# State mixing of the first branch: chunks of 64 tokens and a recurrence of four steps over all heads

## What was changed

The state mixing works in chunks of 64 tokens instead of 128: the level 64 of the inversion goes, so do `rhs0`, `s1` and `rhs1`, and all four tiles (8 heads) go through one step together. The part of the right-hand side that needs no state is formed for all chunks at once (`kv`). The recurrence is four steps: `u` (solve in one chunk), `s` (new state), `as` (state into the next chunk's right-hand side and output); `o` adds the last output. Nearly all of these matmuls have 64 rows and 64 columns of the array. `natk` is done for both halves of the tokens, and evictions take two tiles or all four at once. The orders of the three engines are made anew. The diff, cut to its core; of the steps it shows the new lines and leaves out the waits, and the old lines stand in the kernel above:

```diff
+LEVELS = (16, 32)
...
 WORK = [
     ("xs", 0), ("norm", 0), ("lam",), ("lora",), ("up",), ("upg",), ("kkq",), ("kk",), ("kkn",), ("prepa",),
-    ("prepb",), ("rk",), ("bon",), ("blk",), ("sel",), ("natv",), ("sol", 0), ("natk",), ("sol", 1), ("mat", 0,
-    "ab"), ("sol", 2), ("mat", 0, "akb"), ("sol", 3), ("mat", 1, "ab"), ("sol", 4), ("mat", 1, "akb"), ("back",),
-    ("place", 0), ("m1", 0, 16), ("m1", 1, 16), ("dxy", 0, 16), ("dxy", 1, 16), ("m1", 0, 32), ("m1", 1, 32),
-    ("dxy", 0, 32), ("dxy", 1, 32), ("m1", 0, 64), ("m1", 1, 64), ("dxy", 0, 64), ("dxy", 1, 64), ("place", 1),
-    ("rhs0", 0), ("rhs0", 1), ("u0", 0), ("u0", 1), ("s1", 0), ("s1", 1), ("rhs1", 0), ("rhs1", 1), ("u1", 0),
-    ("u1", 1), ("o", 0), ("o", 1), ("mat", 2, "ab"), ("mat", 2, "akb"), ("mat", 3, "ab"), ("mat", 3, "akb"), ("m1",
-    2, 16), ("m1", 3, 16), ("dxy", 2, 16), ("dxy", 3, 16), ("m1", 2, 32), ("m1", 3, 32), ("dxy", 2, 32), ("dxy", 3,
-    32), ("m1", 2, 64), ("m1", 3, 64), ("dxy", 2, 64), ("dxy", 3, 64), ("rhs0", 2), ("rhs0", 3), ("u0", 2), ("u0",
-    3), ("s1", 2), ("s1", 3), ("rhs1", 2), ("rhs1", 3), ("u1", 2), ("u1", 3), ("o", 2), ("o", 3), ("gn1",),
-    ("gn2",), ("bz", 0), ("gn3",), ("bz", 1), ("btri", 0), ("rope", 0), ("bav", 0), ("bz", 2), ("btri", 1),
+    ("prepb",), ("rk",), ("bon",), ("blk",), ("sel",), ("natv",), ("sol", 0), ("natk", 0), ("sol", 1),
+    ("mat", 0, "ab"), ("mat", 1, "ab"), ("sol", 2), ("mat", 0, "akb"), ("sol", 3), ("mat", 1, "akb"), ("sol", 4),
+    ("back",), ("place",), ("natk", 1), ("m1", 0, 16), ("m1", 1, 16), ("dxy", 0, 16), ("dxy", 1, 16), ("m1", 0, 32),
+    ("m1", 1, 32), ("dxy", 0, 32), ("dxy", 1, 32), ("kv",), ("u", 0), ("ov",), ("s", 0), ("as", 1), ("u", 1),
+    ("s", 1), ("as", 2), ("u", 2), ("s", 2), ("as", 3), ("u", 3), ("o",),
+    ("gn1",), ("gn2",), ("bz", 0), ("gn3",), ("bz", 1), ("btri", 0), ("rope", 0), ("bav", 0), ("bz", 2), ("btri", 1),
...
 STEPS = placed(
-    "+ D0-2 +3 D3-4 + D5 + D6 + D7-9 +4 D10-14 + D15-18 + D19 +3 D20 +2 D21 +5 D22-23 +3 D24 +2 D25-26 +6 D27 +2 "
-    "D28 +7 D29 +2 D30 +4 D31 +2 D32 +2 D33 +2 D34 +2 D35 +14 D36 +2 D37 +4 D38 +2 D39 +2 D40 + D41 + D42 + D43 "
-    "+2 D44-45 +2 D46 + D47 +2 D48-49 +3 D50 + D51 +3 D52 +3 D53 + D54 + D55 +2 D56 + D57 + D58 +4 D59-60 +2 D61 "
-    "+2 D62 + D63 + D64 + D65-67 + D68-71 + D72-81 + ")
+    "+ D0-2 +2 D3-4 +2 D5 + D6-9 +2 D10 + D11-17 + D18 +3 D19 +4 D20 +2 D21 +2 D22 +4 D23-24 +4 D25-26 +9 D27-29 "
+    "+3 D30 + D31 + D32 + D33 + D34 + D35 + D36 + D37 + D38 + D39 + D40-41 + D42 +3 D43-44 + D45-46 +4 D47 + "
+    "D48-49 +2 D50 + D51 +4 D52 +3 D53-55 +4 D56-57 + D58 +4 D59-60 +4 D61-62 + D63 + D64 + D65-68 + D69-77 + "
+    "D78-80 + D81")
...
-        yf = sb("yf", [P, 2, 4, C])
+        yf = sb("yf", [P, BT, 4, HD])
...
+        BKn2 = unit(2).rearrange("p (a c) -> p a c", a=2)
+        KV = unit(6).rearrange("p (q h c n) -> p q h c n", q=2, h=2, c=BT)
+        NU = unit(5).rearrange("p (q c h n) -> p q c h n", q=4, c=2, h=2)
...
+        ABT = inv[:, 0:2048].rearrange("p (c i n) -> p c i n", c=BT, i=4)
+        KBT = inv[:, 2048:4096].rearrange("p (c i n) -> p c i n", c=BT, i=4)
+        X = inv[:, 4096:5120].rearrange("p (c i n) -> p c i n", c=BT, i=4)
+        Y = inv[:, 5120:6144].rearrange("p (c i n) -> p c i n", c=BT, i=4)
+        M1 = unit(1).rearrange("p (c i n) -> p c i n", c=BT, i=4)
...
+        def nat(c, b):
+            return BLK[b ^ (c & 1)]
+        def nat_rows(q):
+            return q // 2, q % 2
...
                 elif kind == "natk":
+                    if c == 0:
...
+                    else:
...
+                    for bk, src in ((7 if c else 6, K), (3, A_)):
+                        for cc in range(BT):
+                            last = pe.transpose(bank[bk][:, cc * P:(cc + 1) * P], src[:, cc, c * C:(c + 1) * C],
+                                                cst("ident"))
                     last.then_inc(pe_["natk"], 1)
                 elif kind == "mat":
+                    what, i = s[2], ORD[s]
                     if i >= 2:
...
+                    elif i == 0:
...
+                    b0, src = 3 + 2 * (i % 2), A_ if what == "ab" else K
+                    for cc in (2 * c, 2 * c + 1):
+                        for ch in range(2):
+                            col = ((cc & 1) * 2 + ch) * 2 * HD
+                            first = cc == 2 * c and ch == 0
+                            split = what == "ab" and cc & 1
+                            for part in ((0,), (1,)) if split else ((0, 1),):
+                                for b in range(2):
+                                    to = BLK[b] if what == "ab" and part[0] == 0 and cc & 1 else nat(cc, b)
+                                    for hp in range(2):
+                                        rows = BLK[hp]
+                                        rhs = AR[rows, cc, ch, part[0]:part[-1] + 1, BLK[b]]
+                                        at = slice(col + HD * part[0], col + HD * (part[-1] + 1))
+                                        last = mm(bank[b0 + hp][to, at],
+                                                  src[rows, cc, ch * C + HD * b:ch * C + HD * (b + 1)], rhs, first, True)
                     last.then_inc(pe_["mat"], 1)
                 elif kind == "m1":
                     if s[2] == LEVELS[0]:
...
                     else:
...
+                    for cc in (2 * c, 2 * c + 1):
+                        for i in range(4):
+                            cols = slice(((cc & 1) * 4 + i) * HD, ((cc & 1) * 4 + i + 1) * HD)
+                            for b, o in zip(BLK, OTHER):
+                                last = mm(bank[4 + 2 * c][o, cols], ABT[b, cc, i, 0:HD], X[b, cc, i, :],
+                                          cc == 2 * c and i == 0, True)
                     last.then_inc(pe_["m1"], 1)
                 elif kind == "dxy":
...
                     if s[2] == LEVELS[0]:
...
+                    else:
...
+                    for cc in (2 * c, 2 * c + 1):
+                        for i in range(4):
+                            cols, first = slice(((cc & 1) * 4 + i) * HD, ((cc & 1) * 4 + i + 1) * HD), cc == 2 * c and i == 0
+                            for b, o in zip(BLK, OTHER):
+                                if s[2] < LEVELS[-1]:
+                                    mm(bank[4 + 2 * c][b, cols], Y[o, cc, i, :], M1[o, cc, i, :], first, True)
+                                last = mm(bank[5 + 2 * c][o, cols], M1[o, cc, i, :], Y[o, cc, i, :], first, True)
                     last.then_inc(pe_["dxy"], 1)
+                elif kind == "kv":
...
                     for ch in range(2):
                         for hp in range(2):
+                            for k in range(2):
+                                col = (ch * 4 + hp * 2 + k) * HD
+                                for odd in range(2):
+                                    for b in range(2):
+                                        cc = 2 * k + odd
+                                        rows = nat(cc, b)
+                                        last = mm(bank[3 + odd][BLK[b], col:col + HD], KBT[rows, cc, 2 * hp + ch, 0:HD],
+                                                  Vn[rows, ch, cc * P + hp * HD:cc * P + (hp + 1) * HD],
+                                                  ch == hp == k == 0, True)
+                    last.then_inc(pe_["kv"], 1)
+                elif kind == "u":
+                    ch, b = nat_rows(c)
+                    if c == 0:
...
+                    else:
...
+                    for k in range(2):
                         for hp in range(2):
+                            col = (k * 2 + hp) * HD
+                            for odd in range(2):
+                                cc = 2 * k + odd
+                                last = mm(bank[6][nat(cc, b), col:col + HD], yf[BLK[b], cc, 2 * hp + ch, :],
+                                          KV[BLK[b], ch, hp, cc, :], k == hp == 0, True)
+                    last.then_inc(pe_["u"], 1)
+                elif kind == "ov":
...
+                    for cc in range(BT):
+                        for ch in range(2):
+                            cols = slice((cc * 2 + ch) * HD, (cc * 2 + ch + 1) * HD)
+                            for b in range(2):
+                                for hp in range(2):
+                                    rows = nat(cc, b)
+                                    mm(bank[5 + 2 * (b ^ (cc & 1))][BLK[hp], cols],
+                                       Vn[rows, ch, cc * P + hp * HD:cc * P + (hp + 1) * HD],
+                                       KBT[rows, cc, 2 * hp + ch, HD:2 * HD], cc == ch == 0, False)
+                elif kind in ("s", "o"):
+                    q = 3 if kind == "o" else c
+                    ch, b = nat_rows(q)
...
+                    for cc in range(BT):
+                        cols, rows = slice((cc * 2 + ch) * HD, (cc * 2 + ch + 1) * HD), nat(cc, b)
+                        for hp in range(2):
```

(169 more changed lines are left out.)

161 lines of the change are left out of this document (44 added, 117 removed), and 26 rows, old and new, of tables (ACT_STEPS, DVE_STEPS).

## The program it belongs to

```python
def step(S, inp):
    r_t, w_t, k_t, v_t, kk_t, a_t = inp
    sa = jnp.einsum('bhvk,bhk->bhv', S, -kk_t)
    S = (S * w_t[:, :, None, :] + sa[..., None] * (kk_t * a_t)[:, :, None, :]
         + v_t[..., None] * k_t[:, :, None, :])
    return S, jnp.einsum('bhvk,bhk->bhv', S, r_t)

_, o = lax.scan(step, S0, xs)      # 256 steps
```

## The kernel as it stood

| | before |
|---|---|
| three executions | 1028.5, 1030.74, 1035.65 us |
| span of the profiled execution, first to last instruction | 1026.6 us |
| PE (TensorE) busy | 1008.1 us, 98% |
| PEld (its weight loads) busy | 932.0 us, 91% |
| DVE (VectorE) busy | 816.6 us, 80% |
| ACT (ScalarE) busy | 616.9 us, 60% |
| chain that ended last | PE 86%, DVE 9%, ACT 2% |
| mean granted TensorE clock | 0.996 |

### Its profile

One profiled execution on the slowest core, in us unless ns is written; L12 is line 12 of the kernel. 1 busy time (PEld: TensorE's weight loads), 2 busy tenths in 40 slices (PEclk: granted clock), 3 DMA queues, 4 the chain that ended last, 5 costly groups with the idle time before them and its releaser, 6 DMA issues.

```text
span 1026.6 us, 22212 instructions
## 1 busy us (share of the span) xinstructions
PE 1008.1 (98%) x8278; PEld 932.0 (91%) x8278; DVE 816.6 (80%) x1365; ACT 616.9 (60%) x967; POOL 11.9 (1%) x30
## 2 busy tenths in 40 slices
PE   8999999999999999999999999999999999999997
PEld 7998988899999999999999989789999999998886
DVE  6799763897797898878778996649977878888785
ACT  7964333656556665666689533246656565667665
POOL 0000000100000000000000000010000000000000
PEclk9999999999999999999999999999999999999999
DMA  8452342335545565555544534224445545565554
GB/s 301 148 182 103 104 146 81 114 111 178 162 154 179 180 209 183 189 185 184 191 142 145 185 99 144 88 74 142 139 153 167 182 164 185 172 219 185 192 192 152
DMA packets 46392, 164.42 MB, mean 160 GB/s; under 512 B 5888, under 2 KB 6064, under 8 KB 46304
## 3 DMA queue, kind: packets, MB, share of 16 engines
q1 hardware_dynamic: 44640, 160.19, 46.8%
q0 software_dynamic: 800, 1.33, 0.6%
q10 hardware_dynamic: 864, 1.63, 0.5%
HBM read 161.56 MB, written 1.05 MB: 158 GB/s over the span
## 4 chain that ended last, share of the span: by engine, by line
PE 86%; DVE 9%; ACT 2%; issue 2%; DMA 1%; SPq 0%; DVEq 0%; ACTq 0%
PE psum L471 85%; DVE sb_lo L1317 2%; ACT sb_rw L927 1%; DVE sb_inv L1566 1%; DVE sb_inv L1525 1%; DMA sb_x<-x_t 1%; DVE sb_inv L1528 1%; PE psum L789 1%; ACT sb_hh L927 0%; DVE sb_rw L1609 0%; DVE sb_yf L1590 0%; DVE sb_qb L1375 0%; ACT sb_hi L927 0%; DVE sb_rw L1496 0%; DVE sb_inv L1502 0%
## 5 line engine op out<-in xcount | busy, mean ns | idle before, releaser
L927 ACT ACTIVATE sb_hi<-sb_raw 128x1024 fp32r<-128x1024 f32 (+1 forms) x298 | 310.4, 1052 | 170.7 <-PE psum L471 161.2
L1317 DVE TENSOR_TENSOR sb_lo<-sb_raw,sb_hi 128x1024 fp32r<-128x1024 f32 x296 | 358.0, 1219 | 53.2 <-ACT sb_hi L927 52.9
L471 PE MATMUL psum<-sb_hh,sb_hi 128*128 128x256 f32 x1184 | 344.2, 291 | 3.2 <-DVE sb_hl L1324 2.1
L471 PE MATMUL psum<-sb_hl,sb_hi 128*128 128x256 f32 x1184 | 335.3, 283 | 0.0
L471 PE MATMUL psum<-sb_hh,sb_lo 128*128 128x256 f32 x1184 | 335.1, 283 | 0.0
L471 PE MATMUL psum<-sb_o,sb_hi 128*128 128x256 f32 (+1 forms) x1376 | 276.0, 314 | 1.3 <-DVE sb_o L1338 1.3
L471 PEld LDWEIGHTS psum<-sb_hh,sb_hi 128*128 128x128 f32 x1184 | 227.0, 192 | 17.9 <-issue 10.9
L471 PEld LDWEIGHTS psum<-sb_o,sb_hi 128*128 128x128 f32 x1376 | 224.1, 191 | 14.6 <-DVE sb_o L1338 1.7
L471 PEld LDWEIGHTS psum<-sb_hl,sb_hi 128*128 128x128 f32 x1184 | 227.3, 192 | 0.8 <-issue 0.5
L471 PEld LDWEIGHTS psum<-sb_hh,sb_lo 128*128 128x128 f32 x1184 | 227.2, 192 | 0.0
L471 PE MATMUL psum<-sb_o,sb_lo 128*128 128x256 f32 x880 | 193.9, 283 | 0.0
(11 more groups left out here) (187 smaller groups left out, 1027.7 us busy)
## 6 DMA issues: line engine op xcount, KB each, us to landing
sb_raw<-w_stream SPq DMA_DIRECT2D x299, 512.0 KB, 3.3
sb_pm<-mix_par ACTq DMA_DIRECT2D x2, 512.5 KB, 3.4
y_t<-sb_rw SPq DMA_DIRECT2D x4, 256.0 KB, 2.1
sb_cf<-const_f SPq DMA_DIRECT2D x1, 550.0 KB, 9.3
sb_pm<-mix_par SPq DMA_DIRECT2D x1, 512.5 KB, 10.9
sb_raw<-w_stream SPq DMA_DIRECT2D x2, 256.0 KB, 4.4
sb_x<-x_t ACTq DMA_DIRECT2D x2, 256.0 KB, 4.4
sb_x<-x_t SPq DMA_DIRECT2D x1, 512.0 KB, 6.7
```

The lines of the kernel that those rows point to most:

```text
L471: return pe.matmul(out, lhsT, rhs, start=start, stop=stop, skip_group_check=True)
L927: return act.activation(out, in_, func, scale=scale, bias=bias, **kw)
L1317: tt(lo[:, s, :], raw[:, s, :], hi[:, s, :].bitcast(F32), ALU.subtract).then_inc(lo_done, 1)
```

## Expected

The prediction took TensorE, busy 98% of the span, as the bound. State mixing falling from 82 to 54 us saves 28 us, less 4 us for waits and switches: 24 us, giving 1007 us, range 997 to 1020 us.

## Measured

Faster: a run takes 2.9% less time than it did.

After the change four executions took 999.1 to 1002.01 us, median 1000.6 us, beside 1030.37 us for four of the kernel before (the three of the table above and one of 1030.0 us). The ratio is 0.971 (95% interval 0.968 to 0.974), so about 29.6 us less. The profiled execution took 999.85 us, its span is 997.7 us (1026.6 before).

A forecast was written before the change was run, and what follows sets the result against it.

The forecast's parts named there:

- TensorE's work sets the end: Whole span: TensorE is busy 98% and hardly waits between dense slabs, so its time matters unless the new order makes it wait.
- 82 us of state mixing down to 54 us: State mixing, both layers: TensorE time falls from about 82 to 54 us, 28 us less.
- 24 to 31 ns an instruction: New state mixing: some 1,860 instructions in both layers, mostly 64 x 64 pieces on two or four quadrants, about 50 us.
- 71 ns for an instruction in one quadrant: Old level-64 inversion: 16 instructions in one quadrant take 1.14 us, 71 ns each.
- the 125 ns taken for a 128 x 128 matmul: A 128 x 128 matmul with 64 columns takes 125 ns, from 8 in 1.00 us.
- Why the old work was dear: Old state mixing, about 82 us in both layers: dear because many of its matmuls use the array badly.
- 4 us given back for waits and switches: Serial recurrence, slab-free run from m1 to kv, and more dense/small switches: 4 us lost, though slabs should cover most evictions.
- The way to the other side: Recurrence pieces at 71 ns add 27 us, chain waits 12 us: 1042 us; chance of being slower 0.03.

## Afterwards

### Why the prediction was right, and where its terms were off

The prediction said 1007 us (997 to 1020), from 28 us less TensorE work and 4 us given back. The change measured 1000.6 us, a ratio of 0.971 (0.968 to 0.974), 29.6 us less.

**The main cause.** TensorE is busy 98% of the span, and what it does for the state mixing shrank: the stretches between the dense slabs in which it runs fell from 39.9 to 25.9 us in layer 0 and nearly as much in layer 1, 27.7 us of the 28.9 us that the span lost. With chunks of 64 there are 512 products of 64 x 64 x 64 a layer instead of 816, at the same price by stage (building the triangular matrices, `mat`, 30 and 32 ns a product, the solving part 48 and 47 ns), and the last level of the inversion is gone with its round trips to VectorE. With the matmuls of `mat` and of the inversion issued twice in the changed kernel, 288 products a layer more, it was 23.7 us slower. With level 64 of the inversion alone taken out of the old kernel, it was 12.7 us faster (ratio 0.985 to 0.991), about two fifths of the gain.

**TensorE's work sets the end.** Right: PE's idle time was 18.5 us before and 20.1 after, while its busy time fell by 30.5 us.

**82 us of state mixing down to 54 us.** The difference was right, but with luck: as pure work the two sums were 6 and 7 us too high. By the timeline the stretches took 79.9 us before and 52.2 after, and 4.0 and 5.3 us of that were idle, so the work was 75.9 and 46.9 us, 29 us less. The old sum added busy times of groups, which overlap with their neighbours. In the new one, 24 to 31 ns an instruction was taken, and the pieces cost 15 ns where four quadrants take turns, 30 ns on two.

**71 ns for an instruction in one quadrant.** Misread: it is 1.14 us over 16 instructions, and the 1.14 us include the last one's full 0.22 us, of which each other one adds only its distance to the next. From start to start neighbours are 58 ns apart. The same division is in the 125 ns taken for a 128 x 128 matmul with 64 columns: 0.81 us for eight of them to the next slab is 101 ns.

**Why the old work was dear.** Wrong in its reason. The prediction held that many old shapes use the array badly. With every matmul of the old kernel's state mixing that fills 128 columns of the array cut into two halves, same arithmetic, it gained only 2.9 us (0.995 to 0.999), and the old `mat` was as cheap per product as the new one. Only level 64 stood out, at 161 ns a product, and mostly by its round trips: with three quarters of its matmuls left out the time did not move (0.998 to 1.003), because waits on VectorE took their place, and the granted clock fell, to a mean of 0.77 over 5 us in layer 0 and to 0.50 in layer 1.

**4 us given back for waits and switches.** Too much by about 3 us: idle time in the stretches of the state mixing grew by 1.3 us in both layers together. That is half of the gap between 24 us and 29.6; some 1 us is the work above, 1.2 us of the span lies outside these stretches, and 0.7 us is between the span and the times. The waits were also not where they were expected. The recurrence, the serial chain from one chunk to the next, has nearly none: a slab stands between nearly all its steps. Taking these slabs out cost 21.3 us, 12.8 of them new idle time, so the interleaving hides much more than the 4 us that were thought to remain. What grew is one new wait in each layer, of 1.35 and 1.62 us, in the inversion's long run of small matmuls without a slab; the waits for other engines became fewer. The new wait ended in both layers 1.3 us after a 16 KB packet of instructions had landed, and there was more of such waiting (8.9 us instead of 3.0) when the matmuls of `mat` and of the inversion were issued twice. So the cause is most likely the supply of instructions, which the prediction did not have among its terms; no run shows it by itself.

**The way to the other side.** The prediction's scenario for a loss was that the pieces of the recurrence run at the price of a single quadrant and that the chain waits, together 1042 us. The danger was real: with the same matmuls sorted by quadrant the kernel took 1040.06 us in one execution, slower than before the change. But an instruction in one quadrant costs 58 ns there, not 71, and the recurrence and its output hold only 13 of the 41 us, where the scenario had 27; the rest is in `mat` and the inversion.

Open: how the gain splits between the lower count in the recurrence and its fewer steps was not tried alone, nor was cutting the old matmuls by rows of the array.

### What to carry to other kernels

Where one engine is full, count the arithmetic in units of the smallest block, and price it by stage from the start-to-start times of the timeline; shapes that look wasteful may not be. A short dependent step must be priced with its round trip, and is worth removing whole: here leaving out three quarters of the matmuls of level 64 gave nothing, dropping the level whole 12.7 us. Small matmuls kept their low price here only where neighbours lay in different quadrants, and a chain of them only where dense work stood between its steps. A long run of small matmuls should be checked for waits put down to issue, since each here followed the loading of instructions.

### What the hardware showed that was not expected

Taking work off TensorE can lower its clock. With three quarters of the matmuls of one inversion level left out, the granted clock fell to a mean of 0.77 over 5 us in layer 0 and to 0.50 in layer 1, and the dense slabs there took 4.2 and 5.1 us instead of 2.9; with the dense slabs taken out of the recurrence it stood at 0.50 (1.2 GHz) for some 17 us, and at least 5 of them were fully busy, before it rose again. A float32 matmul instruction of 64 x 64 with 64 columns costs 15 ns in a row of 128 that takes turns on four quadrants, 30 ns on two, 58 ns on one, while the profile gives about 220 ns as the mean of each. And TensorE can be short of instructions: where small matmuls start 15 to 30 ns apart, single waits of 0.7 to 2.4 us ended 1.3 to 1.6 us after a 16 KB packet of instructions had landed, and where they start some 50 ns apart there were none.
